# Banded attention: ScalarE copies the transposed probabilities ahead of squaring the stored outputs

## The chip, the core and the metric

The kernel runs on one core of one Trainium2 chip. The core has four computing engines that run their own instruction streams and meet at semaphores: TensorE (PE; its weight loads are shown as PEld), VectorE (DVE), ScalarE (ACT) and GpSimd (POOL). SyncE (SP) issues most of the DMA transfers. The metric is the device time of one execution in microseconds (us), median of several runs.

## The reference

One step of a decoder layer: a gated linear recurrence and a sliding-window attention side by side on 512 prompt tokens (and 8 single decode tokens), an output projection, layer normalisation, and a mixture of 32 experts. The change touches the prompt attention and the group normalisation that follows it:

```python
def sink_softmax(s, mask, sinks):
    s = jnp.where(mask, s, -jnp.inf)
    ...
    p = jax.nn.softmax(jnp.concatenate([s, sk], axis=-1), axis=-1)
    return p[..., :-1]

def window_attention_prompt(q, k, v, sinks):   # 4 blocks of 128 queries
    ...
    s = jnp.einsum('bnqkgd,bnskd->bnkgqs', qb, kb).astype(jnp.float32) * (HEAD_DIM ** -0.5)
    ...
    p = sink_softmax(s, mask, sinks)
    o = jnp.einsum('bnkgqs,bnskd->bnqkgd', p.astype(vb.dtype), vb)
    return o.reshape(Bn, T, ATTN_WIDTH)

mix = jnp.concatenate([rms_norm(y_lru, g_lru), rms_norm(y_att, g_attn)], axis=-1) @ w_out
```

There are 8 query heads in 2 groups of 4 (each group shares keys and values). A query block sees its own 128 keys and the 128 before it; block 0 has only its own. `rms_norm` needs the squares of the attention output, summed over its 512 columns.

## The kernel before

The instruction streams are written by hand, one per engine, with explicit semaphores; each engine executes in the written order. The program has stages: input projection and recurrence (to about 162 us), the banded attention (to about 207 us), output projection and layer normalisation (to about 285 us), routing (to about 320 us), then fifteen expert steps, and the final sum.

The attention goes over query blocks b = 0 to 3. For each block:

- *scores*: PE makes the scores of the eight heads (line 1747), up to two blocks ahead; DVE adds the mask and takes the maxima (line 1178).
- *exponentials* (`exps`, lines 881 and 883): ACT. DVE adds the sums and takes the reciprocal (`denominators`, lines 1191 and 1192), then scales the four heads of the first group (line 1196), while POOL scales those of the second (line 663).
- *transposes* (line 1764): PE turns the probabilities into two PSUM banks in turn. There are four groups of four (own and previous keys, for both head groups; block 0 has two groups). The third group needs the bank of the first, so it waits until ACT has copied that.
- *copies* (`evacuate_PT`, line 897): ACT copies each group, 128x512, from PSUM to the tile PT. The first copy of a block also waits until PE has read PT for the block before (`O_ps`).
- *O(b)* (line 1776): PE multiplies values with PT, eight matmuls of 128x512 (four in block 0), into PSUM bank 6.
- *store(b)* (`store_O`, line 1204): DVE multiplies bank 6 by the norm's gain and writes it into yT.
- *squares(b)* (`squares`, line 902): ACT squares bank 6, 128x512, into qT. It waits until the store is done (`O_stored`), so that two engines don't read the bank at one time.

Bank 6 is free for O(b) only when store(b-1) and squares(b-1) are done. PE waits for all that in `weigh(b)`, behind the block's transposes:

```python
pe.wait_ge(O_stored, 2 * b)
pe.wait_ge(sq_ready, FW + b)
pe.wait_ge(PT_ready, first + n)
```

Between the blocks PE also does matmuls of the modulation (line 1615), the last of them between O(1) and the transposes of block 2; DVE finishes that modulation at lines 1062 and 1065. Behind O(3), PE goes on with the first half of the recurrence's output projection (line 1817), which needs nothing of the attention, then sums the squares over columns (line 1834, behind squares(3)), and then does the output projection (line 1848). POOL prepares rows for the layer normalisation from line 672 on, behind a DMA of the modulation.

ACT's loop runs five turns, b = 0 to 4. In turn b it does the exponentials of block b, then squares(b-2), then the copies of block b-1. So ahead of the copies of block 2, for instance, stand squares(1). Three places are spoken of below: block 1 with squares(0), block 2 with squares(1), block 3 with squares(2).

Of the kernel before, what the change touches and what calls it, by code (L numbers as in the profile page):

```python
# [73 lines left out]
def build(nc, A, O):  # L74
    ctx = ExitStack()
    with ctx:
# [689 lines left out]
        def _(act):  # L766
# [111 lines left out]
            def exps(b):  # L878
                keys = slice(0, 2 * P) if b else slice(P, 2 * P)
                act.wait_ge(nb_ready, 2 * (b + 1))  # L880
                act.activation(es[:, b % 2, :], es[:, b % 2, :], ACT.Exp).then_inc(exp_done, 1)
                for h in range(NH):
                    act.activation(Pm[b % 3][:, h, keys], Pm[b % 3][:, h, keys], ACT.Exp, scale=SCALE,
                                   bias=nb[:, b % 2, h:h + 1], accum_out=sums[:, b % 2, h:h + 1]).then_inc(exp_done, 1)

            def pt_count(b):
                return 0 if b == 0 else 2 + 4 * (b - 1)

            def evacuate_PT(b):

                first = pt_count(b)
                kbs = (0, 1) if b else (1,)
                for n, (kb, kv) in enumerate((kb, kv) for kv in range(NKV) for kb in kbs):
                    act.wait_ge(PT_ps, first + n + 1)
                    if b and n == 0:
                        act.wait_ge(O_ps, b)
                    act.activation(PT[:, kb, kv, :], B[4 + n % 2][:, :], ACT.Copy).then_inc(PT_ready, 1)

            def squares(b):

                act.wait_ge(O_stored, 2 * (b + 1))
                act.activation(qT[:, :, b * P:(b + 1) * P], B[6][:, :].rearrange("p (g q) -> p g q", q=P), ACT.Square).then_inc(sq_ready, 1)

            for b in range(TT + 1):
                if b < TT:
                    exps(b)
                if b >= 2:
                    squares(b - 2)
                if b >= 1:
                    evacuate_PT(b - 1)  # L910
            squares(TT - 1)
            act.wait_ge(ms_ready, 1)
            act.activation(rs[:, :], rs[:, :], ACT.Sqrt).then_inc(rs_ready, 1)
# [1132 lines left out]
```

## Time and profile before

| | |
|---|---|
| Time, three runs | 614.56 us (613.45 to 614.86) |
| Span of the profiled execution, first to last instruction | 612.8 us |
| PE busy | 481.9 us (79%) |
| DVE busy | 226.3 us (37%) |
| ACT busy | 156.9 us (26%) |
| POOL busy | 117.8 us (19%) |

Of the profiled execution only the span is known; the median of the runs is 1.7 us above it. Busy time is an average over stages with different limits, so the page tells which engine the end hangs on only through its chain: the work that ended last, followed back step by step to what released it. Of that chain each engine has a share. Within a stage, the timeline of an engine shows when an instruction ran, and in brackets how long the engine was idle before it and who ended that idle time. Neighbouring instructions of one kind are merged, with their count. The granted clock of PE (PEclk) is 1.00 at 2.4 GHz and 0.50 at 1.2 GHz.

### The profile page before, as it was taken

The page shows a single profiled execution, that of the slowest core. Times are in us where ns is not written, and L with a number is a line of the kernel's source. Part 1 is how long each engine was busy: PE and PEld are TensorE (multiplying, and loading weights), DVE is VectorE, ACT ScalarE, POOL GpSimd, SP SyncE. Part 2 cuts the span into 40 slices and gives each one's busy share as a digit, 9 for nine tenths or more (in the row PEclk, how much of TensorE's full clock was granted, in tenths as well). Part 3 has the DMA queues.
Part 4 walks back from the last instruction along what each step waited for, and adds up shares of the span by engine and source line. Part 5 has one row for each costly group of instructions (what it writes and reads, how often), then busy time and mean ns, then how long its engine had stood idle before and what let it go on. Part 6 is the DMA issues. An engine that isn't in the chain of part 4 may idle for free.

```text
span 612.8 us, 8765 instructions
## 1 busy us (share of the span) xinstructions
PE 481.9 (79%) x2936; PEld 258.7 (42%) x2937; DVE 226.3 (37%) x575; ACT 156.9 (26%) x339; POOL 117.8 (19%) x181
## 2 busy tenths in 40 slices
PE   1769999999988899986167873738888888788484
PEld 0437777788634344443152331313433334334221
DVE  0252533332687249898871111001111111111117
ACT  1211444451666302322010111011111111111224
POOL 5030002000085422022020222020222122222100
PEclk9969999999999899997557998779999999999867
DMA  7994783620391971128986799999999898999793
GB/s 276 400 351 181 248 298 113 230 74 0 113 406 60 384 210 68 70 106 337 405 320 267 288 421 420 420 421 419 420 401 419 359 417 314 409 419 297 189 199 140
DMA packets 48721, 172.99 MB, mean 282 GB/s; under 512 B 14953, under 2 KB 24225, under 8 KB 33311
## 3 DMA queue, kind: packets, MB, share of 16 engines
q1 hardware_dynamic: 39210, 150.74, 65.0%
q0 software_dynamic: 9136, 21.76, 9.7%
q8 instruction: 14, 0.23, 0.2%
q10 hardware_dynamic: 340, 0.09, 0.1%
q14 instruction: 21, 0.16, 0.1%
HBM read 162.07 MB, written 27.71 MB: 310 GB/s over the span
## 4 chain that ended last, share of the span: by engine, by line
PE 62%; DMA 16%; DVE 12%; issue 6%; ACT 2%; SPq 1%; POOL 0%; POOLq 0%; DVEq 0%
PE PB L1678 17%; PE PB L1953 15%; DMA wB<-in_w_up 9%; PE PB L1978 7%; PE PB L1848 6%; PE PB L1615 3%; DMA x_tok<-in_x_sample 3%; DMA y_dram<-ysam,sidx 2%; DMA ada<-in_w_ada 2%; PE PB L2004 2%; PE PB L1999 2%; PE PB L1747 1%; DMA parts<-y_dram 1%; PE PB L1776 1%; PE PB L1690 1%
## 5 line engine op out<-in xcount | busy, mean ns | idle before, releaser
L1953 PE MATMUL PB<-wA,XT 128*32 128x512 f32 x480 | 114.2, 629 | 47.8 <-DMA wB<-in_w_up 26.6
L1953 PE MATMUL PB<-wB,XT 128*32 128x512 f32 x480 | 114.0, 630 | 0.0
L1678 PE MATMUL PB<-hT,win 128*128 128x256 f32 (+1 forms) x448 | 104.2, 393 | 2.0 <-DVE hT L1081 2.0
L1678 PEld LDWEIGHTS PB<-hT,win 128*128 128x128 f32 x448 | 86.2, 195 | 22.6 <-issue 9.3
L1953 PEld LDWEIGHTS PB<-wA,XT 128*32 128x32 f32 x480 | 37.5, 115 | 117.7 <-issue 113.3
L1501 DVE SCALAR_TENSOR_TENSOR z<-silu_g,w_now,PB 128x256 f32<-128x256 f32 x15 | 7.2, 481 | 144.5 <-ACT silu_g L959 144.5
L1978 PE MATMUL PB<-wA,zT 128*32 128x512 f32 x240 | 55.3, 602 | 5.7 <-ACT zT L961 5.7
L1978 PE MATMUL PB<-wB,zT 128*32 128x512 f32 x240 | 55.3, 603 | 0.0
L1848 PE MATMUL PB<-wout,yT 128*128 128x512 f32 x112 | 48.8, 593 | 0.0
L959 ACT ACTIVATE silu_g<-PB 128x256 f32<-128x256 f32 x15 | 5.8, 384 | 137.9 <-PE PB L1953 137.9
L727 POOL COPY sidx<-idx_all 128x2 int32 (+1 forms) x15 | 2.7, 179 | 180.2 <-ACT ysam L968 138.5
L1507 DVE TENSOR_TENSOR yo<-PB,gate_row 128x512 f32<-128x512 f32 x15 | 10.4, 692 | 71.3 <-PE PB L1978 60.6
L1848 PEld LDWEIGHTS PB<-wout,yT 128*128 128x128 f32 x112 | 21.0, 190 | 25.8 <-issue 25.7
L1953 PEld LDWEIGHTS PB<-wB,XT 128*32 128x32 f32 x480 | 29.5, 115 | 0.5
L1978 PEld LDWEIGHTS PB<-wA,zT 128*32 128x32 f32 x240 | 15.5, 111 | 31.0 <-issue 29.8
L1932 PE MATMUL PB<-ident,X 128*128 128x128 f32 x128 | 22.4, 302 | 2.9 <-issue 2.2
L663 POOL TENSOR_SCALAR P<-P,rden 128x256 f32<-128x256 f32 (+1 forms) x16 | 14.3, 907 | 53.5 <-DVE rden L1192 53.5
L1932 PEld LDWEIGHTS PB<-ident,X 128*128 128x128 f32 x128 | 17.8, 198 | 15.7 <-issue 14.9
L1615 PE MATMUL PB<-ada,cT 128*32 128x512 f32 x160 | 21.9, 641 | 3.0 <-DVE cT L1019 1.5
L966 ACT ACTIVATE ysam<-PB 128x512 f32<-128x512 f32 x15 | 9.0, 597 | 55.4 <-PE PB L1978 46.8
L633 POOL DMA_DIRECT2D ada<-in_w_ada x12 | 6.7, 561 | 77.6 <-PE PB L1615 77.6
L719 POOL DMA_INDIRECT X<-h_dram,gidx x15 | 15.7, 1048 | 12.9 <-POOL gidx L717 12.9
(431 smaller groups left out, 672.1 us busy)
## 6 DMA issues: line engine op xcount, KB each, us to landing
wB<-in_w_gate SPq DMA_DIRECT2D x24, 1024.0 KB, 14.3
wB<-in_w_up SPq DMA_DIRECT2D x24, 1024.0 KB, 18.9
wB<-in_w_down SPq DMA_DIRECT2D x24, 1024.0 KB
ada<-in_w_ada POOLq DMA_DIRECT2D x12, 1024.0 KB, 7.1
ada<-in_w_ada SPq DMA_DIRECT2D x8, 1024.0 KB, 11.6
wA<-in_w_gate SPq DMA_DIRECT2D x8, 1024.0 KB, 15.6
wA<-in_w_up SPq DMA_DIRECT2D x8, 1024.0 KB, 18.7
wA<-in_w_down SPq DMA_DIRECT2D x8, 1024.0 KB
```

Source lines behind the costliest of these rows:

```text
L663: pool.tensor_scalar(Pm[b % 3][:, h, keys], Pm[b % 3][:, h, keys], rden[:, b % 2, h:h + 1], None, ALU.mult).then_inc(P_ready, 1)
L719: pool.indirect_dma_start(X[j][:, :], None, h_dram[:, :], bass.IndirectOffsetOnAxis(ap=gidx[:, j:j + 1], axis=0), bounds_check=NT - 1, oob ...
L966: act.activation(ysam[:, 512:D], B[6][:, :], ACT.Copy).then_inc(y_a, 1)
L1507: dve.tensor_tensor(yo[:, 0:512], B[5][:, :], gate_row[:, 0:512], ALU.mult).then_inc(y_v, 1)
L1615: last = pe.matmul(B[7 if r == 2 else 4][32 * g:32 * g + 32, :], cT[:, k, :], w[:, g * 512:(g + 1) * 512], start=(k == 0), stop=(k == KD - 1))
L1678: last = pe.matmul(B[(q % 2) * 2 + h][:, 0:cn], win[:, n % 3, k, col:col + P], hT[:, k, c0:c0 + cn], start=(k == 0), stop=(k == KD - 1))
L1848: last = pe.matmul(B[2 * g + c][:, :], yT[:, FW * g + f, t * P:(t + 1) * P], wout[:, FW * g + f, c * 512:(c + 1) * 512], start=(f == 0), s ...
L1932: last = pe.transpose(B[half][:, (k % 4) * P:(k % 4 + 1) * P], X[p][:, k::KD], ident[:, :])
L1953: last = pe.matmul(B[2][32 * g:32 * g + 32, :], XT[:, k, 32 * g:32 * g + 32], gu[:, :, k, :], start=(k == 0), stop=(k == KD - 1))
L1978: last = pe.matmul(B[5 + c][32 * g:32 * g + 32, :], zT[:, k, 32 * g:32 * g + 32], w[:, dn:dn + 512], start=(k == 0), stop=(k == 1))
L1999: pe.matmul(PB[PAIR[t]][SG * g:SG * (g + 1), c, :], stack[0:3 * SG, g % 2, :], parts[t][0:3 * SG, g, c * 512:(c + 1) * 512], start=True, s ...
L2004: last = pe.matmul(PB[PAIR[t]][:, c, :], tok_hot[:, t * P:(t + 1) * P], yo[:, c * 512:(c + 1) * 512], start=False, stop=True)
```

## The change

In ACT's loop two `if` blocks change places: in each turn, the copies of block b-1 come first, squares(b-2) second.

```diff
             for b in range(TT + 1):
                 if b < TT:
                     exps(b)
+                if b >= 1:
+                    evacuate_PT(b - 1)
                 if b >= 2:
                     squares(b - 2)
-                if b >= 1:
-                    evacuate_PT(b - 1)
             squares(TT - 1)
```

No instruction is added or removed, and on the other engines the order is as before. ACT's stream before, from the exponentials of block 2 on; in brackets what the instruction waits for, L881 and L883 are exponentials, L897 copies, L902 squares:

```order
 L881 ACTIVATE es<-es 128x8 [waits nb_ready]
 L883 ACTIVATE P_107,sums<-P_107,nb 128x256 x8
 L902 ACTIVATE qT<-PB 128x4x128 [waits O_stored]
 L897 ACTIVATE PT<-PB 128x512 [waits O_ps,PT_ps]
 L897 ACTIVATE PT<-PB 128x512 [waits PT_ps] x3
 L881 ACTIVATE es<-es 128x8 [waits nb_ready]
 L883 ACTIVATE P_105,sums<-P_105,nb 128x256 x8
 L902 ACTIVATE qT<-PB 128x4x128 [waits O_stored]
 L897 ACTIVATE PT<-PB 128x512 [waits O_ps,PT_ps]
```

This is squares(0) and the copies of block 1, then squares(1) and the first copy of block 2. The same stretch of ACT's stream in the changed kernel:

```order
 L881 ACTIVATE es<-es 128x8 [waits nb_ready]
 L883 ACTIVATE P_107,sums<-P_107,nb 128x256 x8
 L897 ACTIVATE PT<-PB 128x512 [waits O_ps,PT_ps]
 L897 ACTIVATE PT<-PB 128x512 [waits PT_ps] x3
 L902 ACTIVATE qT<-PB 128x4x128 [waits O_stored]
 L881 ACTIVATE es<-es 128x8 [waits nb_ready]
 L883 ACTIVATE P_105,sums<-P_105,nb 128x256 x8
 L897 ACTIVATE PT<-PB 128x512 [waits O_ps,PT_ps]
 L897 ACTIVATE PT<-PB 128x512 [waits PT_ps] x3
 L902 ACTIVATE qT<-PB 128x4x128 [waits O_stored]
```

Squares(0) and squares(1) now stand behind the four copies of the next block. ACT's last turn before, from the copies of block 2 to the square root of the norm (L913):

```order
 L897 ACTIVATE PT<-PB 128x512 [waits PT_ps] x3
 L902 ACTIVATE qT<-PB 128x4x128 [waits O_stored]
 L897 ACTIVATE PT<-PB 128x512 [waits O_ps,PT_ps]
 L897 ACTIVATE PT<-PB 128x512 [waits PT_ps] x3
 L902 ACTIVATE qT<-PB 128x4x128 [waits O_stored]
 L913 ACT_TABLE_LOAD
```

and in the changed kernel, from the copies of block 2 and squares(1) on:

```order
 L897 ACTIVATE PT<-PB 128x512 [waits PT_ps] x3
 L902 ACTIVATE qT<-PB 128x4x128 [waits O_stored]
 L897 ACTIVATE PT<-PB 128x512 [waits O_ps,PT_ps]
 L897 ACTIVATE PT<-PB 128x512 [waits PT_ps] x3
 L902 ACTIVATE qT<-PB 128x4x128 [waits O_stored] x2
 L913 ACT_TABLE_LOAD
```

Before, the square between the two blocks' copies is squares(2), and the one behind them squares(3). In the changed kernel the square ahead of the last copies is squares(1), and squares(2) and squares(3) follow each other behind them.

## Rows read from the trace of the kernel before

**Rows 1.** The page: busy time by engine, and the chain's shares.

```profile
PE 481.9 (79%) x2936; PEld 258.7 (42%) x2937; DVE 226.3 (37%) x575; ACT 156.9 (26%) x339; POOL 117.8 (19%) x181
...
PE 62%; DMA 16%; DVE 12%; issue 6%; ACT 2%; SPq 1%; POOL 0%; POOLq 0%; DVEq 0%
PE PB L1678 17%; PE PB L1953 15%; DMA wB<-in_w_up 9%; PE PB L1978 7%; PE PB L1848 6%; PE PB L1615 3%; DMA x_tok<-in_x_sample 3%; DMA y_dram<-ysam,sidx 2%; DMA ada<-in_w_ada 2%; PE PB L2004 2%; PE PB L1999 2%; PE PB L1747 1%; DMA parts<-y_dram 1%; PE PB L1776 1%; PE PB L1690 1%
```

**Rows 2.** The chain, O(1) to the projection: start us, us, what.

```profile
189.66 1.94 PE PB L1776 x8
...
193.45 0.60 PE PB L1764 x4
...
194.08 0.61 ACT PT L897
...
194.82 0.64 PE PB L1764 x4
...
195.48 1.09 ACT PT L897 x2
196.58 0.14 issue
196.71 1.95 PE PB L1776 x8
...
198.69 0.42 DVE yT L1204
...
200.50 0.02 ACT qT L902
...
201.00 0.60 ACT PT L897
...
203.62 3.58 PE PB L1776 x8
207.20 3.63 PE PB L1817 x8
```

**Rows 3.** Timeline of ACT: start us, us, instruction, [idle before <-releaser].

```profile
184.04 0.60 ACT L902 ACTIVATE qT<-PB 128x512 f32<-128x512 f32 x1 [1.54 <-DVE yT L1204]
187.03 1.09 ACT L897 ACTIVATE PT<-PB 128x512 f32<-128x512 f32 x2 [2.39 <-PE PB L1764]
188.43 1.08 ACT L897 ACTIVATE PT<-PB 128x512 f32<-128x512 f32 x2 [0.32 <-PE PB L1764]
189.41 0.21 ACT L881 ACTIVATE es<-es 128x8 f32<-128x8 f32 x1
...
193.45 0.60 ACT L902 ACTIVATE qT<-PB 128x512 f32<-128x512 f32 x1
...
200.50 0.60 ACT L902 ACTIVATE qT<-PB 128x512 f32<-128x512 f32 x1 [3.93 <-DVE yT L1204]
...
209.06 0.60 ACT L902 ACTIVATE qT<-PB 128x512 f32<-128x512 f32 x1 [5.58 <-DVE yT L1204]
```

**Rows 4.** Timeline of PE: gaps ahead of matmuls and transposes.

```profile
181.86 1.06 PE L1615 MATMUL PB<-ada,cT 128*32 128x512 f32 x8 [1.45 <-DMA ada<-in_w_ada]
...
194.82 1.06 PE L1764 MATMUL PB<-ident,P 128*128 128x128 f32 x8 [0.34 <-ACT PT L897]
...
201.73 1.06 PE L1764 MATMUL PB<-ident,P 128*128 128x128 f32 x8 [2.06 <-ACT PT L897]
203.62 3.58 PE L1776 MATMUL PB<-PT,vtok 128*64 128x512 f32 x8 [0.83 <-ACT PT L897]
```

**Rows 5.** Stretches: length, busy (count) of each engine, granted clock, DMA.

```profile
182.00:184.00 2.00, 2.00 (x11) 0.68 (x7) 1.91 (x5) 0.50 (x3) 2.00 (x3) 1.00 1.02 415
...
186.39:189.66 3.27, 2.10 (x17) 1.67 (x16) 3.02 (x15) 2.31 (x6) 1.27 (x2) 1.00 0.02 5
193.38:196.71 3.33, 2.16 (x20) 1.73 (x17) 3.06 (x9) 2.85 (x7) 1.06 (x1) 1.00 0.08 15
...
203.62:207.13 3.51, 3.51 (x8) 0.83 (x8) 0.00 (x0) 0.00 (x0) 0.00 (x0) 0.52 1.04 424
```

**Rows 6.** Timelines of DVE and POOL, block 2 and behind it.

```profile
193.52 0.69 DVE L1062 TENSOR_TENSOR m_sb<-PB,b_row 128x512 f32<-128x512 f32 x1
...
198.69 1.78 DVE L1204 TENSOR_TENSOR yT<-PB,gA 64x256 f32<-64x256 f32 x4 [1.33 <-PE PB L1776]
...
223.83 1.41 DVE L1291 SCALAR_TENSOR_TENSOR u<-PB,rT,u 128x512 f32<-128x512 f32 x2 [6.80 <-PE PB L1848]
...
195.65 3.82 POOL L663 TENSOR_SCALAR P<-P,rden 128x256 f32<-128x256 f32 x4 [3.45 <-DVE rden L1192]
207.95 2.35 POOL L672 TENSOR_TENSOR gb<-mod 128x1024 f32<-128x1024 f32 x1 [8.48 <-DMA mod<-in_ln_b]
```

## The prediction

> **What bounds the kernel now.** I read the page first, then the chain of waits around the change, then the engines' timelines there, then the granted clock by stretch. The page gives TensorE (PE) 79% of the span and ScalarE (ACT) 26%, and the chain of work that ended last is 62% PE and 2% ACT [rows 1]. So ACT's order matters only where PE stands still for it, and the chain shows where that is [rows 2]. In the notation of the section on the kernel, block 2 goes like this: its first transposes run from 193.45, the first copy from 194.08, the other transposes from 194.82, the last two copies from 195.48 for 1.09 us, 0.14 us of hand-over, and O(2) from 196.71. From the first transposes to O(2) that is 3.26 us, and nothing in it belongs to the squares. They (of block 1) ran from 193.45 to 194.05 [rows 3], just while PE made the transposes that the copies need anyway: today squares(1) costs nothing.
>
> In block 3 it is otherwise. O(2) ends at 198.66 and O(3) starts at 203.62: 4.96 us instead of 3.26. The chain there runs over VectorE's (DVE) store of block 2 (198.69, to 200.5), over squares(2) on ACT, and only then over the first copy at 201.00 [rows 2]. ACT stood idle for 3.93 us ahead of squares(2), waiting for the store [rows 3], with the transposes of block 3 already made; PE idled 2.06 us for the copy [rows 4]. This is what the change reaches. In block 1 ACT waited 1.54 us for a store too (squares(0) at 184.04), but then 2.39 us more for the transposes, and squares(1) followed the exponentials without idle time: there the order cost nothing [rows 3].
>
> There is a second cost in that place. The granted clock was 1.00 (2.4 GHz) through the transposes of blocks 1 and 2 and the O behind them, but 0.52 (about 1.2 GHz) over O(3) [rows 5]: its eight matmuls took 3.58 us, those of O(2) 1.95 [rows 2]. The PE work ahead of the fall was 1.06 us of transposes between idle gaps of 2.06 and 0.83 us [rows 4].
>
> **The change part by part.** Nothing is added or removed: three ACTIVATEs of 0.60 us (line 902) each move behind the four copies (line 897) of their turn. No DMA and no other engine's instruction moves. Three places follow.
>
> Block 1: squares(0) now runs behind the copies of block 1. O(1) waits for it, as for the copies. An ACT instruction that follows a copy without idle time costs the engine 0.49 us (two copies in 1.08 us of which one is 0.60; after the copies from 188.43 the next instruction starts at 189.41, 0.98 us later, two steps of 0.49) [rows 3]. So O(1) starts at 190.15 instead of 189.66: **+0.49 us**. Behind squares(0) in ACT's queue stand the exponentials of block 3, which come 0.49 us later too and end near 194.0. Who waits for them is DVE's denominators of block 3, but DVE first has the modulation (line 1062, 193.52 before) [rows 6], which waits for PE and so moves by the same 0.49 us: no further cost. GpSimd's (POOL) half of the scaling of block 3, 195.65 to 199.47 [rows 6], moves to 199.96, and the transposes that need it start at about 200.96.
>
> Block 2: the same with squares(1). The copies start 0.63 us behind the transposes as before, since ACT is free by then, and O(2) waits for one more instruction: **+0.49 us**, so O(2) from 197.69 to about 199.64.
>
> Block 3: the copies need only the transposes and the end of O(2) (the wait on O_ps). So the block takes the 3.26 us of block 2 plus 0.49 us of squares(2) at its end, 3.75 us, instead of 4.96: **-1.21 us**. That squares(2) doesn't wait there: the store of block 2 takes 1.78 us [rows 6] from 199.67 and ends at 201.45, while the copies end only at about 202.7. O(3) starts at 203.39.
>
> The path without the clock: 0.49 + 0.49 - 1.21 = **-0.23 us**. If a square behind copies costs its whole 0.60 us and 0.02 of hand-over, all three cost 0.13 more each, and the sum is +0.16; I take 0.49 since it is what the rows of the same queue show.
>
> The clock: the idle time of PE inside block 3 becomes 0.34 (as in block 2) and 0.83 + 0.49 = 1.32 us, with all sixteen transposes, 2.1 us of work, between 199.6 and 203.4. The rows that come nearest: block 2 had sixteen transposes with gaps of 0.34 and 0.83 and kept 1.00; a gap of 1.45 us at 180.4, with 1 us of matmuls ahead of it, kept 1.00 as well [rows 4, 5]; eight transposes with 2.06 and 0.83 fell. Block 3 of the changed kernel is nearer to the first two, so I take O(3) at full clock: 3.58 - 1.95 = **-1.63 us**. Ends: 0 (it falls as now) and -1.63. The same longer gap of 1.32 us comes ahead of O(1) and O(2), which have the clock now: there the ends are 0 and +1.6 each, and I take 0.
>
> One rule speaks against this. That the clock holds over the sixteen transposes of block 2 is in [rows 5]. The Trainium skill, page "TensorE: Matmul & The Clock Gate", section "Part 4: PE-mode transpose", says that transposes do not count as a busy PE for the clock in the way that matmuls do. By that rule the stretch ahead of O(3) is still without counted work, only shorter, the clock term is 0 instead of -1.63, and the sum is -0.23. The trace speaks for a weaker form at most: blocks 1 and 2 had some 3.3 us each of transposes and gaps alone and kept 1.00.
>
> Sum: -0.23 - 1.63 = **-1.86 us**. Where it goes: behind O(3) PE has the first half of the projection (207.20, 3.63 us), which covers the store of block 3 and squares(3) (to 209.66), both tied to O(3) as before [rows 2, 3]. DVE waits 6.80 us for PE at 223.83 and POOL's line 672 had its DMA at 207.95, so neither takes over [rows 6]. From there PE, then DVE, then routing and the expert steps follow each other in the chain, and the expert weights are asked for by steps of that chain, so I let the gain through whole. The sum is made against the trace's span, 612.8 us; the median of the runs is 614.56, 1.7 above, and I take that difference as fixed: 614.56 - 1.86 = 612.7.
>
> **The rivals.**
> *The clock falls over O(3) all the same.* For it: the skill's rule above, and that 1.32 us of gap is longer than the 0.83 of block 2. Against: [rows 5]. The path's -0.23 alone: 614.3, no change that can be measured. (About 0.2%, 1.2 us, is what a measurement of this kernel can tell from none.)
> *The low stretch moves, or comes in addition* (the other side). The price of a fall is that of O(3): 1.63 us. It comes in blocks 1 and 2 because PE now idles 1.32 us instead of 0.83 ahead of O(1) and O(2). One fall there with O(3) at full clock: 612.7 + 1.6 = 614.3, no change. One with O(3) still low: 614.33 + 1.63 = 616.0, slower; with both, 617.6. It decides from two falls in the three blocks on. Against it: the gap of 1.45 us that kept 1.00.
> *The gain is lost later.* The expert steps wait for weight DMAs (9% of the chain [rows 1]); if these transfers hold their place in time, the -1.86 is taken up there and the time stays 614.6. Against: they are released by PE's own steps.
>
> **How the numbers follow.** Forecast (612.7) 0.50; clock falls over O(3) alone 0.20; one fall moved to block 1 or 2 (614.3) 0.12; gain lost later (614.6) 0.09; two or more falls (616.0) 0.09. Faster by over 0.2% is the first: 0.50. Within 0.2%: 0.20 + 0.12 + 0.09 = 0.41. Slower: 0.09. The range takes in all but the last: from 612.7 less the spread that the runs shown have below their median (1.1) to 614.6 plus 0.39 for the dearer squares plus 0.3 of spread: 611.6 to 615.3. The forecast's own range is 611.6 to 613.4.
>
> **What would show it.** Right: O(1) and O(2) start about 0.5 us later against the end of their last copies, with line 902 between; in the last turn ACT's copies follow the transposes, 0.34 us of idle PE instead of 2.06, line 902 without idle time behind them; from O(2)'s end to O(3)'s start 3.75 us; O(3) in 1.95 us with the clock at 1.00. Wrong: a granted clock of 0.5 over O(1), O(2) or O(3); line 902 waiting for the store in block 3; or the projection at line 1848 starting 1.9 us earlier while the expert steps end where they did.

## The result: 2 to 3 us faster, about 2 us of it in the attention

The median went from 614.67 us (20 runs, 609.98 to 616.25) to 611.0 us (20 runs, 608.66 to 613.4); the ratio is 0.995, with a 95% interval of 0.9936 to 0.9964, which is 2.2 to 3.9 us. Four later comparisons of the same two kernels gave ratios of 0.9934, 0.9969, 0.9959 and 0.997; over all runs the mean is 613.96 us before (155 runs) and 611.49 us after (50 runs), 2.5 us less. One more run of the kernel before, of 621.95 us, lies far from all others and is left out of that mean. The span of the profiled execution is 609.2 us against 612.8.

The page of the changed kernel, beside [rows 1]: busy time of ACT and of the others hardly differs, PE has 4.6 us less, and ACT's share of the chain rose from 2% to 3%.

```profile
PE 477.3 (78%) x2936; PEld 256.4 (42%) x2937; DVE 227.3 (37%) x575; ACT 156.7 (26%) x339; POOL 118.0 (19%) x181
...
PE 61%; DMA 16%; DVE 12%; issue 6%; ACT 3%; SPq 1%; POOL 0%; POOLq 0%; DVEq 0%
```

The chain of the changed kernel from the last copies of block 1 to the projection (start us, us, what), beside [rows 2]:

```profile
188.35 1.08 ACT PT L897 x2
189.44 0.50 ACT qT L902
189.93 0.09 issue
190.02 1.94 PE PB L1776 x8
...
193.81 0.60 PE PB L1764 x4
...
195.85 1.08 ACT PT L897 x2
196.93 0.50 ACT qT L902
197.43 0.09 issue
197.52 1.94 PE PB L1776 x8
199.46 0.60 PE PB L1764 x4
200.06 0.02 issue
200.08 0.61 ACT PT L897
...
201.49 1.08 ACT PT L897 x2
202.57 0.50 ACT qT L902
203.07 0.09 issue
203.16 1.94 PE PB L1776 x8
205.10 3.63 PE PB L1817 x8
```

All three squares are now in the chain, 0.50 us each, and DVE's store has left it. The first copy of block 3 follows its transposes by 0.02 us.

From the timelines of the changed kernel in block 3: DVE's store, beside [rows 6], ACT, beside [rows 3], and PE, beside [rows 4]:

```profile
199.50 1.78 DVE L1204 TENSOR_TENSOR yT<-PB,gA 64x256 f32<-64x256 f32 x4 [1.78 <-PE PB L1776]
```

```profile
200.08 1.09 ACT L897 ACTIVATE PT<-PB 128x512 f32<-128x512 f32 x2 [2.66 <-PE PB L1764]
201.49 1.08 ACT L897 ACTIVATE PT<-PB 128x512 f32<-128x512 f32 x2 [0.32 <-PE PB L1764]
202.46 0.60 ACT L902 ACTIVATE qT<-PB 128x512 f32<-128x512 f32 x1
206.95 0.60 ACT L902 ACTIVATE qT<-PB 128x512 f32<-128x512 f32 x1 [3.89 <-DVE yT L1204]
```

```profile
200.82 1.06 PE L1764 MATMUL PB<-ident,P 128*128 128x128 f32 x8 [0.34 <-ACT PT L897]
203.16 1.94 PE L1776 MATMUL PB<-PT,vtok 128*64 128x512 f32 x8 [1.27 <-ACT qT L902]
```

And stretches of it, from the first transposes of each block to its O, and O(3) itself, beside [rows 5] (the granted clock is the figure ahead of the DMA share):

```profile
186.31:190.02 3.71, 2.10 (x17) 1.67 (x16) 3.45 (x15) 2.76 (x7) 1.72 (x2) 1.00 0.00 0
193.75:197.52 3.77, 2.15 (x20) 1.73 (x17) 3.50 (x10) 2.85 (x7) 1.51 (x2) 1.00 0.09 19
199.39:203.16 3.77, 2.16 (x18) 1.73 (x17) 1.69 (x4) 2.66 (x5) 0.43 (x1) 1.00 0.72 265
203.16:205.03 1.87, 1.87 (x8) 0.55 (x8) 0.00 (x0) 0.00 (x0) 0.00 (x0) 1.00 0.95 370
```

The store of block 2 is over at 201.28, so squares(2) at 202.46 has no idle time ahead of it. PE's gap of 2.06 us has shrunk to 0.34, the next has grown from 0.83 to 1.27. The clock is 1.00 in all four stretches: the low stretch over O(3) is gone and none has come ahead of O(1) or O(2).

Counted from the first transposes of block 1, O(3) ended 20.81 us later before (186.39 to 207.20) and 18.79 us later in the changed kernel (186.31 to 205.10): **2.0 us** less in the attention. From the second half of the projection's first part (line 1817; 212.68 and 210.58) to the end of the span it is 400.1 and 398.6 us. So this pair of traces has another 1.5 us behind the attention, where nothing was changed. The experiments ask which part of the attention gives what, and whether those 1.5 us belong to the change.

One thing about counts, which matters for the experiments: the profile records each of these FP32 matmuls of 128x512 as two. What the text ahead of the prediction and the prediction itself call the eight matmuls of O are four instructions (two in block 0), and the eight records of line 1817 are four too; transposes have one record each.

### The profile page after: what moved, and what is told of

Same layout as the page of the kernel before. It is cut to its first block, busy times and chain, and to the rows that moved or that the text cites. A ratio compares the mean times of both kernels' runs of the same rounds, so it can differ in the third digit from the quotient of the medians.

```text
span 609.2 us, 8765 instructions
## 1 busy us (share of the span) xinstructions
PE 477.3 (78%) x2936; PEld 256.4 (42%) x2937; DVE 227.3 (37%) x575; ACT 156.7 (26%) x339; POOL 118.0 (19%) x181
## 4 chain that ended last, share of the span: by engine, by line
PE 61%; DMA 16%; DVE 12%; issue 6%; ACT 3%; SPq 1%; POOL 0%; POOLq 0%; DVEq 0%
PE PB L1678 17%; PE PB L1953 15%; DMA wB<-in_w_up 9%; PE PB L1978 7%; PE PB L1848 6%; PE PB L1615 3%; DMA x_tok<-in_x_sample 3%; DMA y_dram<-ysam,sidx 2%; DMA ada<-in_w_ada 2%; PE PB L2004 2%; PE PB L1999 2%; PE PB L1747 1%; DMA parts<-y_dram 1%; PE PB L1690 1%; PE PB L1817 1%
## 5 line engine op out<-in xcount | busy, mean ns | idle before, releaser
L1953 PE MATMUL PB<-wA,XT 128*32 128x512 f32 x480 | 112.9, 623 | 48.6 <-DMA wB<-in_w_up 27.0
L1953 PE MATMUL PB<-wB,XT 128*32 128x512 f32 x480 | 112.6, 624 | 0.0
L1615 PE MATMUL PB<-ada,cT 128*32 128x512 f32 x160 | 21.7, 634 | 3.1 <-DMA ada<-in_w_ada 1.5
```

What stands on the lines that cost most here:

```text
L1615: last = pe.matmul(B[7 if r == 2 else 4][32 * g:32 * g + 32, :], cT[:, k, :], w[:, g * 512:(g + 1) * 512], start=(k == 0), stop=(k == KD - 1))
L1953: last = pe.matmul(B[2][32 * g:32 * g + 32, :], XT[:, k, 32 * g:32 * g + 32], gu[:, :, k, :], start=(k == 0), stop=(k == KD - 1))
```

## The experiments

Theory A: everything is made in the attention, by the three places and the clock over O(3), and goes through to the end as it is. Theory B: part of the gain arises behind the attention, since the later work meets the clock's falls elsewhere. Theory C: a fall ahead of O(3) costs more than the 1.6 us of the trace.

**The last turn alone.**

```diff
+                if b >= 2 and b < TT:
+                    squares(b - 2)
                 if b >= 1:
                     evacuate_PT(b - 1)
-                if b >= 2:
+                if b >= 2 and b == TT:
                     squares(b - 2)
```

(against the changed kernel)

> Only the last turn is changed: copies of block 3 first, squares(2) second; the turns of blocks 1 and 2 are as before. Theory A (all is made in the attention: 0.45 us lost in each of blocks 1 and 2, some 1.25 us won in block 3, 1.6 us won by the clock over O(3)): O(1) and O(2) follow their last copies at once as before, O(3) at clock 1.00, and the time is 0.9 us below the changed kernel and 2.9 us below the one before. Theory B (part of the gain arises behind the attention, since what comes earlier meets a better clock there): more than 3.5 us below the one before.

Measured: 610.48 us (ratio 0.9939, 0.9918 to 0.996; 2.5 to 5.0 us faster). PE's timeline of this kernel:

```profile
189.12 1.94 PE L1778 MATMUL PB<-PT,vtok 128*64 128x512 f32 x8 [0.83 <-ACT PT L897]
...
196.17 1.94 PE L1778 MATMUL PB<-PT,vtok 128*64 128x512 f32 x8 [0.83 <-ACT PT L897]
...
199.47 1.07 PE L1766 MATMUL PB<-ident,P 128*128 128x128 f32 x8 [0.34 <-ACT PT L897]
201.81 1.94 PE L1778 MATMUL PB<-PT,vtok 128*64 128x512 f32 x8 [1.27 <-ACT qT L902]
```

O(1) and O(2) wait 0.83 us for the copies, as before; only O(3) waits 1.27 us for a square. From O(1) to the end of O(3) it is 14.6 us, against 17.5 before: 2.9 us won. So the two first places are a loss that the change need not make.

**The first turns alone**, the mirror image (squares second for b = 2 and 3, first for b = 4).

> Only the turns of blocks 1 and 2 are changed (copies first, squares(0) and squares(1) second); the last turn is as before. Theory A: O(1) and O(2) each start 0.45 us later behind their last copies, PE keeps its 2.06 us gap in block 3 and the low clock over O(3): 0.9 us above the kernel before. Rival (the low stretch moves to O(1) or O(2) behind the longer gaps): 2.5 us above. Theory B: any sign, since the later work meets another clock.

Measured: 615.06 us (ratio 1.0009, 0.9984 to 1.0034). PE waits 1.27 us ahead of O(1) and of O(2), and in block 3 all is as before (PE's timeline, then the stretch of O(3) with its clock, 0.54):

```profile
203.81 1.06 PE L1766 MATMUL PB<-ident,P 128*128 128x128 f32 x8 [2.06 <-ACT PT L897]
205.71 3.53 PE L1778 MATMUL PB<-PT,vtok 128*64 128x512 f32 x8 [0.83 <-ACT PT L897]
```

```profile
205.71:209.24 3.53, 3.53 (x9) 0.90 (x9) 0.00 (x0) 0.00 (x0) 0.00 (x0) 0.54 1.05 427
```

From the first transposes of block 1 (187.58) to the end of O(3) it is 21.7 us, 0.85 more than before: the loss of the two first places. The total's interval (1.0 us faster to 2.1 slower) is too wide to show 0.9 us, but it excludes the 2.5 us of the moved low stretch.

**The gap filled, order of before.** PE does extra matmuls behind the first eight transposes of block 3, in its gap of 2.06 us; two variants, with four and with two (FW is 4).

```diff
                         last.then_inc(PT_ps, 1)
                         n += 1
+                    if b == TT - 1 and kv == 0:
...
+                        for f in range(FW):
+                            pe.matmul(B[3][:, :], yT[:, f, 0:P], wout[:, f, 0:512], start=(f == 0), stop=(f == FW - 1))
```

> The order of before; PE does four extra matmuls of 128x512 (1.81 us at full clock, their result in a free bank is read by no one) in its gap of 2.06 us in block 3, so that it idles less while nothing on the path is longer. Theory A, clock term alone: clock 1.00 over O(3), 1.95 us instead of 3.58, O(3) starts at the same time as before: 1.6 us below the kernel before. Rival (the clock doesn't hang on that gap): O(3) still at 0.5, no change. Theory B: over 2.5 us below.

Measured, four: 612.84 us (ratio 0.9977, 0.9956 to 0.9999). The size was wrong: four of these take 3.60 us, not 1.81, and so they pushed the other transposes back. From O(2) to O(3) it became 8.10 us instead of 6.91. The clock answered as expected all the same: O(3) took 1.94 us. So from the first transposes of block 1 the attention was 0.4 us shorter than before.

> The order of before; two extra matmuls of 128x512 (1.81 us by the 3.6 us that four took; result read by no one) in PE's gap of 2.06 us in block 3, so that the path there stays as before and only PE's idle time shrinks. Theory A: 17.0 to 17.2 us from the start of O(1) to the start of O(3)'s first matmul stays at 13.96, O(3) takes 1.95 us at clock 1.00, and the time is 1.6 us below the kernel before. Theory C: up to 2.5 us below, since the gap's whole clock loss goes. Rival (the gap isn't what the clock falls on): no change.

Measured, two: 609.98 us (ratio 0.9908, 0.9878 to 0.9937; six runs). The same kernel once more, beside other ones:

> The kernel of the half filled gap again (order of before, two extra matmuls in PE's gap of block 3), since its six runs were 4 us below the kernel before, with 1.6 us of that seen in the attention. Theory A: 1.6 us below, the six runs having been a lucky draw; theory B: 3.5 to 4.5 us below again.

Measured: 611.51 us (ratio 0.9962, 0.9943 to 0.9981; 12 runs). PE's timeline in the first of the two traces, and its stretch of O(3):

```profile
198.46 1.88 PE L1772 MATMUL PB<-wout,yT 128*128 128x512 f32 x4
200.68 1.06 PE L1764 MATMUL PB<-ident,P 128*128 128x128 f32 x8 [0.34 <-ACT PT L897]
202.57 1.94 PE L1781 MATMUL PB<-PT,vtok 128*64 128x512 f32 x8 [0.83 <-ACT PT L897]
```

```profile
202.57:204.51 1.94, 1.94 (x9) 0.61 (x9) 0.00 (x0) 0.00 (x0) 0.00 (x0) 1.00 1.02 410
```

From O(1) to O(3) it is 13.96 us (188.61 to 202.57), as before (189.66 to 203.62): the path is untouched, and only the clock over O(3) differs, 1.00 instead of 0.52. This is the clock term by itself, and it shows what it hangs on: PE's gap in block 3, which the two matmuls fill. Useless work in an idle engine made the kernel faster. In the attention that is worth 1.64 us; the totals, 5.6 and 2.3 us below by the ratios (3.9 and 2.6 by the medians), are the first sign of how far two comparisons of one kernel lie apart.

**All behind the attention later.** The changed kernel with useless matmuls between O(3) and line 1817; variants with four, one and two.

```diff
+            for f in range(FW):
+                pe.matmul(B[3][:, :], yT[:, f, 0:P], wout[:, f, 0:512], start=(f == 0), stop=(f == FW - 1))
             first_lru_part(0)
```

> The changed kernel with four extra matmuls of 128x512 (1.81 us at full clock, result read by no one) behind O(3), ahead of the projection's first half: the attention keeps all of its gain, and all work behind it comes 1.8 us later, about where it stands in the kernel before. Theory A (the shift goes through whole): 1.8 us above the changed kernel, and still over 1 us below the kernel before if a part of the 3.1 us doesn't come from the shift. Theory B (what comes later meets a worse clock): about 3 us above the changed kernel, level with the one before.

Measured, four (3.5 us, by the same mistake of size): 613.75 us (ratio 0.9999, 0.9979 to 1.0019). With the true size, theory A puts this kernel some 1.5 us above the one before; the interval ends at 1.2.

> The changed kernel with one extra matmul of 128x512 behind O(3) (0.91 us by the four that took 3.5; result read by no one), so all work behind the attention stands 0.9 us later. Theory A (a shift goes through whole, the surplus over 1.9 us is spread between executions): 0.9 us above the changed kernel. Theory B (the surplus is made by where the later work stands against the clock's falls and rises): another step than 0.9, with another amount of low clock behind the attention.

Measured, one: 612.82 us (ratio 0.998, 0.9959 to 1.0).

> The same with two extra matmuls (1.8 us), so the work behind the attention stands where it does in the kernel before. Theory A: 1.8 us above the changed kernel, that is still 0.8 to 1.2 us below the kernel before. Theory B: level with the kernel before, and as much low clock behind the attention as there.

Measured, two: 611.95 us (ratio 0.9969, 0.9945 to 0.9993). With two, the work behind the attention stands where it does before (less 0.2 us); by theory B the time should have been that of before, and the interval excludes that narrowly. But theory A is missed too: it asked for 1.8 us above the changed kernel, which had 612.38 us on the same chip (the last of its four repeats below), and one and two are in the wrong order. The traces do show the extra work: from the first transposes of block 1 to the second half of line 1817 it is 24.27 us in the changed kernel and 25.13, 25.99 and 27.70 us with one, two and four. The stretch behind took 401.5, 397.7 and 398.3 us, a spread larger than the steps asked for. So these totals decide for neither theory.

**The kernel before again**, three more traces.

> The kernel before, unchanged, as a second trace of it and a measure of the spread. Theory A: from the first transposes of block 1 to the end of O(3) 20.8 us if the clock falls over O(3) alone, 19.2 if it doesn't; from there to the end of the span the same as in any of the other traces, within their spread of some 2 us. Theory C (a fall ahead of O(3) costs more than 1.6 us in some executions, since it can begin earlier, over the transposes): more than 20.8 us for that stretch.

> The kernel before, unchanged, a third trace: what a fall of the clock ahead of O(3) costs. Theory C (it can begin earlier or last longer than in the traces so far, where it cost 1.3 and 1.6 us): over 20.8 us from the first transposes of block 1 to the end of O(3). Theory A: 20.4 to 20.9 us, and the low time of the rest of the span spreads as in the changed kernel. Theory B: the low time behind the attention (108 us outside it in the traces of before so far, 102 to 111 in those in which the clock held) is again at 108 us.

> The same as the third trace of the kernel before, a fourth one: theory C over 20.8 us for that stretch, theory A 20.4 to 20.9 us; theory B 108 us of low clock outside the attention.

Ratios to the kernel before: 0.999 (0.9968 to 1.0013), 0.9998 and 1.0006. O(3) in PE's timelines of the three traces, one row each:

```profile
202.70 3.26 PE L1776 MATMUL PB<-PT,vtok 128*64 128x512 f32 x8 [0.83 <-ACT PT L897]
```

```profile
203.39 3.31 PE L1776 MATMUL PB<-PT,vtok 128*64 128x512 f32 x8 [0.83 <-ACT PT L897]
```

```profile
203.18 3.60 PE L1776 MATMUL PB<-PT,vtok 128*64 128x512 f32 x8 [0.83 <-ACT PT L897]
```

The clock falls over O(3) in each (and in the first-turns kernel): five of five traces that have the gap of 2.06 us. In the thirteen traces without it, of all the other kernels, O(3) took 1.94 us each time. The stretch takes 20.5 to 20.8 us; in the second, the low clock reaches into line 1817 for 0.3 us more. Theory C falls: no trace shows a dearer fall.

**The changed kernel again**, four more traces.

> The changed kernel, unchanged, as a second trace of it. Theory A: 18.8 us from the first transposes of block 1 to the end of O(3), 2.0 us below the kernel before at the end, ratio 0.9967. Theory B (part of the gain arises behind the attention) or C (the fall of the clock in the kernel before costs more than its trace shows): ratio 0.995 again; by B the stretch from the end of O(3) to the end of the span is a microsecond shorter than that of the kernel before, by C it is the same.

> The changed kernel, unchanged, a third trace: 18.8 us from the first transposes of block 1 to the end of O(3), with the clock at 1.00 over O(1) to O(3). Rival (low stretch moved): a fall over O(1), O(2) or O(3) and over 20 us. Theory B: 103 to 106 us of low clock outside the attention on average, theory A as in the kernel before.

> The same as the third trace of the changed kernel, a fourth one: 18.8 us for that stretch and no low clock in it; by theory B 103 to 106 us of low clock outside the attention, by theory A as in the kernel before.

> The changed kernel on the same chip as the two shifted ones and the filled gap, as their base: theory A 2.0 us below the kernel before, theory B 2.7 to 3.1 us below.

Measured: 611.26 us (ratio 0.9934, 0.9907 to 0.9961), 610.88 (0.9969, 0.9938 to 1.0), 610.88 (0.9959, 0.9919 to 1.0) and 612.38 (0.997, 0.9955 to 0.9985). The attention took 18.79 to 18.80 us in all five traces of the changed kernel, with O(3) at 1.94 us. From the second half of line 1817 to the end of the span, as one stretch (first figure its length):

```profile
212.68:612.80 400.12, 298.43 (x1978) 133.38 (x1974) 139.35 (x294) 72.77 (x149) 72.31 (x99) 0.88 0.82 314
```

```profile
210.58:609.20 398.62, 295.73 (x1978) 131.19 (x1974) 140.30 (x294) 72.71 (x149) 75.85 (x100) 0.88 0.83 318
```

```profile
209.45:611.10 401.65, 296.69 (x1978) 134.19 (x1974) 139.35 (x294) 72.70 (x149) 75.01 (x100) 0.88 0.83 316
```

These are the first trace of before, the first of the changed kernel, and the fifth of the changed kernel. The four traces of before have 400.1, 400.7, 397.6 and 400.1 (mean 399.6), the five of the changed kernel 398.6, 400.2, 398.2, 398.6 and 401.7 (mean 399.5). So behind the attention the two kernels are alike as far as nine traces can tell that spread over 4 us, and the 1.5 us of the first pair lie within that spread.

**A better version.** The last turn alone, and the first of the four matmuls of line 1817 goes ahead of O(3), into PE's gap of 1.27 us:

```diff
 def weigh(b):
...
+    if b == TT - 1:
...
+        first_lru_part(0, range(1))
...
-first_lru_part(0)
+first_lru_part(0, range(1, FW))
```

> The last turn alone in the new order, as in the first experiment, and besides the first of the four matmuls of the projection's first half (0.91 us, needed anyway) is done ahead of O(3), in PE's gap of 1.27 us there, instead of behind it. Theory A: O(3) starts as in the first experiment, the remaining three matmuls (2.7 us) still cover the store of block 3 and squares(3) (2.4 us), so the time is 0.9 us below the first experiment and some 3.8 us below the kernel before.

Measured: 609.44 us (ratio 0.9912, 0.9882 to 0.9942; 3.6 to 7.2 us faster), the lowest median of all, though not told apart from the last turn alone by the totals. PE's timeline:

```profile
200.13 1.02 PE L1758 MATMUL PB<-wout,yT 128*128 128x512 f32 x2
201.57 1.94 PE L1790 MATMUL PB<-PT,vtok 128*64 128x512 f32 x8 [0.41 <-ACT qT L902]
203.44 2.84 PE L1758 MATMUL PB<-wout,yT 128*128 128x512 f32 x6
```

O(3) starts 2.34 us behind the last transposes (199.23), as in the last-turn kernel, so the matmul in the gap costs nothing; from O(3) to the second half of the projection's first part it is 6.56 us instead of 7.42. That is the 0.9 us expected.

## Why the prediction was right, and where it was wrong

- **Blocks 1 and 2, +0.49 us each: right.** From the transposes to O it is 3.71 us in both, against 3.27 and 3.26: +0.44 and +0.45. The hand-over behind the square is 0.09 us instead of 0.14 behind a copy. The first-turns kernel confirms the sum (+0.85).
- **Block 3, -1.21 us: right.** From the end of O(2) (199.46) to O(3) (203.16) it is 3.70 us; 3.75 was forecast, 4.96 it was. The square found its input stored, as forecast.
- **The clock, -1.63 us: right.** O(3) took 1.94 us at 1.00. The filled gap isolates it, and the last-turn kernel has it too. The other traces of before put a fall at 1.3 to 1.7 us. The prediction got there by likeness, block 3 being nearer to the rows that kept the clock, at a chance of 0.50 for the whole forecast; it had no account of what makes the clock fall.
- **The clock ahead of O(1) and O(2), nothing: right.** With 1.27 us of gap they stayed at 1.00 in all five traces of the changed kernel and in the three shifted ones. Sixteen transposes with gaps of 0.34 and 1.27 us held 1.00; block 3 before, with O(3) at the low clock behind it, had sixteen as well, with gaps of 2.06 and 0.83 us (the prediction's eight are those between its gaps). The Trainium skill, page "TensorE: Matmul & The Clock Gate", section "Part 4: PE-mode transpose", says that transposes don't count as busy in the way of matmuls. The prediction's rival took from it that the clock would stay low over O(3), and no trace of the changed kernel shows that. Whether transposes count is left open by the runs: between O(2) and O(3) PE did nothing but transposes for 4.96 us before and for 3.70 us in the changed kernel, and the experiment that filled the gap put other matmuls there.
- **What hides what: right.** DVE and POOL did not take over; POOL's line 672 came at 209.09 in the changed kernel, 1.1 us later than before, and its rows were done at 216.3, ahead of their first use by DVE at 223.2.
- **The step that failed is the last, from the sum to the time.** The attention gained 2.0 us in the trace where 1.86 was forecast. The measured medians are 3.7 us apart and the ratio says 3.1, so the time of 611.0 fell 0.6 us below the range. Two terms were mis-sized, both from three runs (613.45 to 614.86). The low end of 611.6 rested on "the spread that the runs shown have below their median (1.1)": twenty runs of the same kernel went from 609.98 to 616.25, 4.7 us below their median, and comparisons of one pair of kernels gave from 1.8 to 4.0 us. The base of 614.56, taken as fixed, is 0.6 us above the mean of 155 runs; with 613.96 the forecast is 612.1 and the low end 611.0. The range was too narrow and stood too high. That the gain goes through whole is borne out within the spread behind the attention.

Open is a remainder. Over all runs the difference is 2.5 us (95% interval about 2.0 to 3.0), the attention's 1.9 to 2.0, so the remainder is at the edge of the noise. From span and mean granted clock of each run, the time at the low clock is 107.5 us before and 102.4 us after on average (twice the missing clock times the span); the low stretch over O(3) is 3.4 us of those 5.1. So the changed kernel seems to have a little less low clock elsewhere. The traces show no place for it: outside the attention the low clock adds up to 103 to 109 us in the four of before and 100 to 109 us in the five of the changed kernel. The shifted kernels don't settle whether the position of the later work makes it.

## What to carry to other kernels

An instruction that waits for another engine should not stand ahead of one whose input is ready: in block 3 the order cost 1.3 us on the path and as much again through TensorE's clock. But the same exchange costs its own length where the wait was hidden; so change the order only in the turns whose trace shows the wait, here the last. And judge a gain of a few tenths of a per cent by the stretch of the trace that was changed, since the totals of this kernel need tens of runs to show it.

## What the runs showed of the hardware that was not expected

The clock can fall earlier, when DMAs land late. In one trace of the changed kernel (a run of 616.62 us) PE did 1.07 us of matmuls between waits of 1.71 and 1.77 us for the modulation's weights, and then the clock stood at 0.50 for 6.8 us; no moved instruction runs ahead of these waits (timeline of PE, then the stretches). So the place where the prediction took a gap of 1.45 us as harmless isn't safe in every execution. These waits alone don't fix it: a trace of the kernel before had 1.06 and 1.82 us around the same matmuls and stayed at 1.00.

```profile
180.31 1.07 PE L1615 MATMUL PB<-ada,cT 128*32 128x512 f32 x8 [1.71 <-DMA ada<-in_w_ada]
183.15 1.94 PE L1615 MATMUL PB<-ada,cT 128*32 128x512 f32 x8 [1.77 <-DMA ada<-in_w_ada]
```

```profile
178.60:181.80 3.20, 1.07 (x9) 0.16 (x8) 3.20 (x7) 3.09 (x14) 3.17 (x5) 1.00 1.01 372
181.80:188.60 6.80, 5.46 (x13) 1.72 (x14) 2.07 (x8) 0.00 (x0) 1.74 (x2) 0.50 0.49 199
```
